# Transposes of normalized rows moved from TensorE to transposing transfers on SyncE's queue

**Trace summary.** How to read it: one execution, slowest core, us unless ns; L and a number is a source line. 1 busy time by engine, 2 the same in 40 slices (tenths; PEclk the granted TensorE clock), 3 DMA queues, 4 the chain that set the end, 5 groups by cost and what they waited for, 6 DMA issues and landing times.

```text
span 2965.5 us, 45114 instructions; the slowest of 8 cores (2946.3 to 2965.5 us)
## 1 busy us (share of the span) xinstructions
PE 2810.3 (95%) x13642; PEld 1332.4 (45%) x13905; DVE 2323.9 (78%) x3529; ACT 1230.6 (41%) x2092; POOL 445.7 (15%) x523
## 2 busy tenths in 40 slices
PE   5748999999999999999999999999999999999997
PEld 2313444444444444444444444444444444445445
DVE  6738789796979788796978789796978889696822
ACT  5257565425243343425243433425243333524231
POOL 0105233111020111101021111102021111101000
PEclk9969999999999999999999999999999999999998
DMA  6958667544544444444444454444444444444436
GB/s 212 169 116 262 208 211 271 175 152 136 186 155 171 149 171 151 170 158 142 178 164 157 150 171 156 168 159 149 171 165 160 150 173 150 156 154 152 149 122 220
DMA packets 177382, 499.74 MB, mean 169 GB/s; under 512 B 14852, under 2 KB 65684, under 8 KB 177145
## 3 DMA queue, kind: packets, MB, share of 16 engines
q1 hardware_dynamic: 162332, 461.05, 45.8%
q10 hardware_dynamic: 7933, 27.92, 2.6%
q0 software_dynamic: 6880, 7.87, 2.1%
HBM read 452.87 MB, written 57.54 MB: 172 GB/s over the span
## 4 chain that ended last, share of the span: by engine, by line
PE 88%; DMA 4%; issue 3%; ACT 2%; DVE 2%; SPq 1%; POOL 0%; ACTq 0%; DVEq 0%; POOLq 0%
PE ps L879 40%; PE ps L911 20%; PE ps L624 17%; PE ps L820 8%; DMA actT<-w_gu 2%; PE ps L487 2%; PE ps L1025 1%; DMA x<-x_p 1%; DVE ac L707 1%; ACT ring L334 1%; PE ps L768 1%; DMA x<-w_gu 1%; PE ps L766 0%; DMA ring<-ws_gu 0%; DMA ws_gu<-ring 0%
## 5 line engine op out<-in xcount | busy, mean ns | idle before, releaser
L707 DVE SCALAR_TENSOR_TENSOR ac<-a_ext,pT,ac 128x512 f32<-128x512 f32 (+1 forms) x2013 | 1346.3, 729 | 10.5 <-ACT ac L701 1.0
L879 PE MATMUL ps<-hnT,ring 128*128 128x512 bf16 (+1 forms) x5871 | 1258.5, 374 | 25.6 <-DMA ring<-ws_gu 4.5
L879 PEld LDWEIGHTS ps<-hnT,ring 128*128 128x128 bf16 x5984 | 586.2, 98 | 694.5 <-issue 30.4
L911 PE MATMUL ps<-ring,actT 128*128 128x512 bf16 x2837 | 629.8, 379 | 3.5
L884 ACT ACTIVATE tmp<-ps 128x512 f32<-128x512 f32 (+1 forms) x374 | 217.1, 582 | 837.2 <-PE ps L879 587.6
L624 PE MATMUL ps<-xnT,ring 128*128 128x512 bf16 (+1 forms) x2500 | 546.8, 374 | 10.5 <-ACT xnT L490 2.6
L911 PEld LDWEIGHTS ps<-ring,actT 128*128 128x128 bf16 x2904 | 283.7, 98 | 344.1 <-issue 10.0
L624 PEld LDWEIGHTS ps<-xnT,ring 128*128 128x128 bf16 x2560 | 249.6, 98 | 286.5 <-issue 12.0
L886 DVE TENSOR_TENSOR actT<-ps,tmp 128x512 bf16<-128x512 f32 (+1 forms) x374 | 249.0, 667 | 70.6 <-ACT tmp L884 68.1
L741 POOL COPY a_ext<-a_ext 128x30 f32<-128x30 f32 x52 | 165.0, 3203 | 562.1 <-DVE ac L707 562.1
L820 PE MATMUL ps<-wo,mixT 128*128 128x512 bf16 x1006 | 227.8, 384 | 14.4 <-ACT mixT L789 10.4
(11 more groups left out here) (103 smaller groups left out, 1737.6 us busy)
## 6 DMA issues: line engine op xcount, KB each, us to landing
ring<-ws_gu SPq DMA_DIRECT2D x340, 512.0 KB, 5.1
ring<-ws_dn SPq DMA_DIRECT2D x170, 512.0 KB, 4.3
ring<-ws_in SPq DMA_DIRECT2D x150, 512.0 KB, 3.4
y_p<-h SPq DMA_DIRECT2D x64, 512.0 KB, 6.1
x<-x_p ACTq DMA_DIRECT2D x48, 512.0 KB, 9.8
x<-w_gu SPq DMA_DIRECT2D x15, 1024.0 KB, 11.5
ws_gu<-ring SPq DMA_DIRECT2D x22, 512.0 KB, 11.8
ring<-ws_dn SPq DMA_DIRECT2D x34, 256.0 KB, 4.0
```

Of the source, the lines that this page charges most:

```text
L707: P.op("dve", lambda e, c=c, k=k: e.scalar_tensor_tensor(out=acv[c], in0=aview(a_ext, c, b, k, b.L, KA - 1), scalar=pT[:, c, k:k + 1], in1 ...
L879: ins = e.matmul(out=bank(pb + gu, N), lhsT=wv[:, dc, q * 128:(q + 1) * 128], rhs=hnT[:, dc, 0:N], start=(dc == 0), stop=(dc == NDC - 1))
L911: ins = e.matmul(out=bank(banks[tt]), lhsT=actT[:, fc, tt * 128:(tt + 1) * 128], rhs=sl[:, f, :], start=(fc == 0), stop=(fc == NFC - 1))
```

**Old kernel.**

| what | value |
|---|---|
| time, median of 3 runs | 2971.04 us |
| the profiled execution's own time | 2967.01 us |
| its span on the slowest core | 2965.5 us |
| spans of the 8 cores | 2946.3 to 2965.5 us |
| TensorE busy with matmuls | 2810.3 us, 95% of the span, 13642 instructions |
| VectorE busy | 2323.9 us, 78% |
| ScalarE busy | 1230.6 us, 41% |
| GpSimd busy | 445.7 us, 15% |
| chain of waits, TensorE's share | 88% |
| SyncE's and ScalarE's transfers of weights, inputs and outputs (q1) | 461.05 MB, 45.8% of the 16 DMA engines |

**Reference program.**

```python
def rms_norm(x, g):
    y = x * lax.rsqrt(jnp.mean(x * x, axis=-1, keepdims=True) + EPS)
    return y * g

def layer(x):
    p = rms_norm(x, norm_mix_pre) @ w_in            # 1024 -> 2560
    a_val, a_gate, g_b, g_c, v = split(p)           # 512 columns each
    a = silu(layer_norm(causal_dwconv31(a_val * sigmoid(a_gate)) + conv_a_b))
    bo = g_b * causal_dwconv3(g_c * v)
    h = x + rms_norm(concat([a, bo]) @ w_out, norm_mix_post)
    gu = rms_norm(h, norm_ffn_pre) @ w_gate_up      # 1024 -> 2 * 2816
    g, u = split(gu)
    return h + rms_norm((silu(g) * u) @ w_down, norm_ffn_post)
```

**Patch.** A new helper `dma_tr` issues one transposing transfer per row tile on SyncE's queue, from `xn` straight to `xnT` or `hnT`, both in SBUF. It is used for `xnT` from block 2 on and for `hnT` from block 1 on; earlier tiles keep the helper `norm_tr` (TensorE and ScalarE). For `xnT` from block 4 on, the place of issue moves from the first half of the down projection to step 15 of the 22 steps of gate and up; for blocks 2 and 3 it stays. For `hnT` the four tiles were issued inside chunks 1 to 3 of the second half of the input projection (tiles 1 and 0, then 2, then 3); now tile 0 comes after chunk 0, and tiles 1 to 3 after chunk 1.

```diff
--- before.py
+++ after.py
@@ -491,6 +491,10 @@
                                            in_=pb.rearrange("p (c t) -> p c t", t=128), func=AF.Copy),
              reads=[("ps", b)], writes=[(dst_name, tt)])
         PS.release(b)
+
+    def dma_tr(xn, xn_r, dstT, dst_name, tt):
+        P.op("sp", lambda e: e.dma_start_transpose(out=dstT[:, :, tt * 128:(tt + 1) * 128], in_=xn),
+             reads=[xn_r], writes=[(dst_name, tt)], dma_slot=("tr", dst_name, tt))
 
     class Blk:
         pass
@@ -610,6 +614,9 @@
 
     def phase0_tr(b):
         for tt in range(b.TT):
+            if b.bi >= 2:
+                dma_tr(xn_t[tt], ("xn", tt), b.xT, b.xTr, tt)
+                continue
             norm_tr(xn_t[tt], ("xn", tt), b.xT, b.xTr, tt)
 
     def win_mm(b, piece, q):
@@ -860,7 +867,9 @@
         return [lambda f=f, tt=tt: f(tt) for f, tt in order[cut:]]
 
     def hn_tr(b, tt):
-        if tt < b.TT:
+        if tt < b.TT and b.bi >= 1:
+            dma_tr(xn_t[tt], ("xn", tt), hnT, "hnT", tt)
+        elif tt < b.TT:
             norm_tr(xn_t[tt], ("xn", tt), hnT, "hnT", tt)
 
     def phaseD(b):
@@ -1157,12 +1166,14 @@
                     phase0_sq(nb)
                 if nb is not None and not late and j == 13:
                     phase0_scale(nb)
+                if nb is not None and not late and j == 15:
+                    phase0_tr(nb)
             set_pool(pool_of("pre", cur))
             for j, _ in enumerate(phaseE_half(cur, 0)):
                 step(conv, 4)
                 if nb is not None and late and j == 0:
                     phase0_scale(nb)
-                if nb is not None and j == 3:
+                if nb is not None and late and j == 3:
                     phase0_tr(nb)
             drain(conv)
             if b is not None and not early:
@@ -1202,14 +1213,13 @@
             btail = phaseB(b)
             set_pool(pool_of("mid", b))
 
-            def mid(c):
-                if c >= 1:
-                    hn_tr(b, c)
-                if c == 1:
-                    hn_tr(b, 0)
-            for c, _ in enumerate(phaseA1p2(nb, mid)):
+            for c, _ in enumerate(phaseA1p2(nb)):
                 if c == 0:
                     run(btail)
+                    hn_tr(b, 0)
+                if c == 1:
+                    for tt in range(1, 4):
+                        hn_tr(b, tt)
                 step(nb.conv, (0, 2, 3, 3)[c])
                 if c == 2:
                     set_pool(pool_of("D", b))
```

**Forecast.** The prediction took TensorE to bound the kernel where the change acts: 2971 us, less 53 us for 120 tiles of transposes, plus 25 us of wait for h, gives 2943 us, with a range of 2913 to 3080 us.

**Effect.** The edit saved 0.74% of the run time.

| what | before | after |
|---|---|---|
| time, median of 7 runs | 2979.59 us | 2952.09 us |
| ratio after to before, 95% interval | | 0.9926 [0.9899, 0.9954] |
| span of the profiled execution, slowest core | 2965.5 us | 2950.5 us |
| spans of the 8 cores | 2946.3 to 2965.5 us | 2908.3 to 2950.5 us |
| TensorE busy | 2810.3 us | 2784.3 us |

The two kernels were timed side by side; both medians include runs in which a die was disturbed, and the ratio leaves those out. It says 0.74% less time, about 22 us.

The account below looks back on a forecast made before the run.

Parts of the forecast that it names:

- TensorE's time: Steady blocks: TensorE alone forms the chain, so 120 row tiles of transposes at 0.445 us come off one for one, 53 us.
- The input's transfers hidden: Gate-and-up stage: the input's transposing transfers are issued some 50 us before their reader, so they add no wait.
- ScalarE's copies off the chain: ScalarE's 120 evictions of transposes go too, but lie off the chain, so no gain was counted for them.
- The wait for h: Before gate and up: TensorE waits 1 to 2 us for h's transposing transfers, in 15 blocks some 20 to 30 us.
- the sum of bytes: Before gate and up: 1.5 MB of weights and 0.75 MB of transposes at 271 GB/s take 8.7 us, to 1241.8.
- a transposing transfer moves at half the rate of a plain one: Before gate and up: assumed for h's transfers, it puts their end at 1244.7 us instead of 1241.8.
- The other side: Transposing transfers take 6 us each, 13 us wait in 15 blocks: about +145 us, 3115 us; over 2% slower, chance 0.32.
- The sum: Whole kernel: 2971 us before, less 53 us of transposes, plus 25 us of wait, gives 2943 us.

**Why the prediction was right, and where its reason was not.**

**The main cause of the outcome, shown.** Transposes cost time only as instructions in TensorE's stream, about 0.4 us per row tile; taken out they give back some 47 us, and the change kept about half of that, 22 us, because its transfers of h were late on SyncE's queue, behind three weight loads, and then met the loads of the next x on the DMA engines. Either one taken away gives the rest back. With the transfers of h issued ahead of the weight loads the kernel took 2923.1 us (0.9840 of before); with the change as it was and only the loads of the next x issued about 10 us later it took 2921.3 us (0.9834); the change itself stands at 0.9926. With TensorE's transposes put back as idle work into the kernel with the transfers ahead it took 2966.91 us (0.9997).

**TensorE's time, forecast 53 us: right within the interval.** The step was that TensorE is the chain, so that 120 tiles of 0.445 us come off one for one. The kernel with the transfers of h ahead is about 47 us faster than before, with an interval of 41 to 54 us, and still has waits for h of 4.6 us in the mean of its cores. The input's 58 tiles alone gave 25 us where 26 were reckoned.

**The input's transfers hidden: right.** They are issued some 50 us before their reader, and with them alone the kernel took 2946.13 us (0.9917), with no wait of TensorE for them on any core.

**ScalarE's copies off the chain: right for their own time, but not without effect.** With 110 us of ScalarE's time saved and TensorE's transposes kept as idle work the time was that of before. What the copies held back was the burst of x: before, ScalarE issued it right after its last copy of h, 1.6 us before gate and up (at 1243.61, gate and up at 1245.20). With the copies gone it comes 3.2 to 3.3 us before TensorE would be ready (at 564.67, due at 568.0 in the block with the longest wait of the slowest core).

**The wait for h, forecast as 1 to 2 us in each of 15 blocks, 20 to 30 us in all: right in size, wrong in its make-up, and the size by luck.** By the ratios the wait cost the metric 26 to 27 us (0.9926 against 0.9840 and 0.9834). Of these some 12 to 14 us are the mean of the cores: the mean span over the runs that the ratios use is 2924.9 us, and 2913.2 us with the transfers ahead, 2911.4 us with x later. The rest is that the slowest core lies 23 us above that mean in the change, and 8 us above it in the other two. In the profiled execution the waits were 7.1 to 35.2 us a core. On the slowest core seven of the eleven were 1.2 to 2.0 us, as forecast, but others took 3.0 to 9.5 us (10.0 on another core), and several blocks had none.

The step that failed is the sum of bytes: three weight loads and three transposes at the best rate of the page, 271 GB/s, with nothing else on the engines. It left out the 2 MB of the next x that ScalarE issues just before gate and up can start. From 567 to 573 us, in the block with 9.46 us of wait, x took 91.5% of the 16 engines' time and SyncE's queue, with the transfers on it, 15.4%. The transfers' place behind the weight loads also cost landing time (median 4.8 us behind them with x moved away, 3.1 us ahead of them), but the stretch had room for that.

Two terms of that sum can be judged. The 271 GB/s was a mean over a fortieth of the span, 74 us, and no limit: from 1242 to 1250 us of the changed kernel the engines moved 375 GB/s. That a transposing transfer moves at half the rate of a plain one was a guess, and it comes out: SyncE's queue took 45.8% of the engines' time for 461.05 MB before and 53.6% for 492.53 MB after, which by our estimate is 1.9 us of all 16 engines for a tile of 256 KB, about 140 GB/s against 340 GB/s for the rest, 0.4 of it (0.5 by the trace with the transfers ahead).

The Trainium skill, page "DMA: Bandwidth & Descriptors", section "Queues, rings and completion order", says that each DMA engine takes turns between the queues that have work for it, packet by packet. The trace agrees that both queues were served in the same stretch, SyncE's with 747 packets of 0.25 KB in the mean and ScalarE's with 335 of 3.7 KB from 567 to 573 us; the turns themselves no run here shows.

**The other side, a transfer of 6 us each and 13 us of wait in 15 blocks: did not come.** An issue takes 1.2 us of SyncE when nothing is in its way, and a landing 3.1 us. Beside other traffic single issues took up to 5.25 us and single landings 12 to 13 us, but the longest wait was 10.0 us and the most on any core 35.2 us in all.

**The sum.** With the measured terms it is 2971 - 47 + 26 = 2950 us, where 2971 - 53 + 25 = 2943 us was forecast. The main step, TensorE's time, holds. The second term, the wait, came out right because the mean wait was smaller than forecast and the spread between the cores, which the forecast did not have, made up for it.

**What stays open.** On core 5 the three issues of the block with the 9.46 us took 8.04 us, and the last stood behind the first load of x (565.01 after 564.67). On core 7 the same three took 6.07 us and were done before x (564.86 before 565.26), and nothing waited. Why SyncE's issues took longer in some blocks and cores than in others was not tried.

**What to carry to other kernels.**

Work that is taken off the engine that bounds the kernel is worth its time on the chain, and moving it to a transfer was free here where its reader is far away; where the reader is next, list everything that will be in flight on all queues in that stretch, not only what stands ahead on the same queue. Look too at what stood behind the work that is taken off another engine, since that now starts earlier. Two remedies were worth the same here: issue a burst whose data is needed a stage later some microseconds later, or put the transfer that the next stage waits for ahead of loads that have a deep buffer. With 8 cores look at each core's waits: here the change took the slowest core's distance from the mean from 9 to 23 us, and the worst core is the time.

**What the runs showed of the hardware.**

- A wait of TensorE can cost more than itself. On core 5 the 352 gate-and-up matmuls of a block took 76.13 us after waits of 1.41 and 1.80 us, 77.82 us after 1.98 and 3.01 us, 78.48 us after 9.46 us and 78.70 us after 6.35 us. In the wait of 9.46 us, with TensorE idle, the granted clock fell from 1.00 (2.4 GHz) to 0.50 (1.2 GHz, from 573.0 us on); it was still 0.50 for the first 4 us of matmuls (577.4 to 581.4 us) and 1.00 from 583.4 us on. Over the 7.6 us from 577.4 us its mean was 0.68, and 0.32 x 7.6 = 2.4 us is what that block lost. The length of the wait alone doesn't settle it: on core 2 a block took 76.13 us after 2.90 us of wait, on core 4 one took 77.82 us after 2.77 us.
- SyncE's issue of a transposing transfer of 128 x 1024 bf16 took 1.22 us alone and up to 5.25 us behind other transfers, and SyncE issued nothing else in that time. Ahead of the weight loads the longest for h was 1.56 us on the slowest core and 2.16 us on any.
- On TensorE a tile of eight transposes took 0.445 us in the chain, 56 ns each; the transfer's shortest landing was 3.0 us. The Trainium skill, page "VectorE: DVE Perf Modes", section "The three transpose paths", gives 390 ns on TensorE and 1309 ns by transfer for one 128 x 128 block. Back to back, both are much below that per block here: eight blocks land in 3.0 us.
- The 120 transfers added 304097 - 177382 = 126715 packets, nearly all under 512 B, and 31 MB to the engines' count. The gate-and-up weight loads did not land later (median 5.1 us before, 4.9 after); those of the input projection did a little (3.4 and 3.8 us).
